# The start of the first expert: an earlier weight split, a third bank for the prompt rows, two gather waits

### What is the reference?

```python
def expert_choice_moe(h, w_router, w_gate, w_up, w_down):
    ...
    aff = jax.nn.softmax(jnp.matmul(xt, w_router, preferred_element_type=jnp.float32), axis=-1)
    cap = CAPACITY_FACTOR * t // N_EXPERTS
    gates, idx = lax.top_k(aff.T, cap)
    xe = xt[idx]
    hid = jax.nn.silu(jnp.einsum('ecd,edf->ecf', xe, w_gate)) * jnp.einsum('ecd,edf->ecf', xe, w_up)
    ye = jnp.einsum('ecf,efd->ecd', hid, w_down)
    contrib = (gates[..., None] * ye.astype(jnp.float32)).astype(h.dtype).reshape(-1, d)
    y = jnp.zeros_like(xt).at[idx.reshape(-1)].add(contrib)
    return y.reshape(b, l, d)
```

### What was edited?

VectorE no longer waits for both gathers before it makes the low part of the first weight chunk, but for a new semaphore `asked`, which GpSimd raises behind the issue of the second gather. For the first expert only (where `e` is a Python integer) the third batch of transposes goes to the bank `ps_y[:, 0]` and does not wait for the first low part of `x`. The condition of the wait for `xp` is written apart from that for `xs`. The three batches are turned by one call, with 8 fillers behind them where there were 5 and 5.

```diff
--- before.py
+++ after.py
@@ -1599,7 +1599,7 @@
     silu_done, hid_done, h_high, h_low = ph.sem("silu_done"), ph.sem("hid_done"), ph.sem("h_high"), ph.sem("h_low")
     xs_in, xp_in, s_added, p_added = (ph.pool_dma_sem(n) for n in ("xs_in", "xp_in", "s_added", "p_added"))
     x_turned, x_high, x_low = ph.sem("x_turned"), ph.sem("x_high"), ph.sem("x_low")
-    joined, scaled = ph.sem("joined"), ph.sem("scaled")
+    joined, scaled, asked = ph.sem("joined"), ph.sem("scaled"), ph.sem("asked")
     pool_order, tally = ph.sem("pool_order"), ph.sem("tally")
     XB = 3
 
@@ -1607,8 +1607,12 @@
 
         return xT[:, 4 * n:4 * n + 4, h, 0:CAP_S] if n < 2 else xT[:, :, h, CAP_S:CAP]
 
-    def x_psum(n):
-        return ps_t[:, n % 2, :].rearrange("p (k c) -> p k c", k=4 if n < 2 else 8)
+    def x_bank(e, n):
+
+        return ps_y[:, 0] if isinstance(e, int) and n == 2 else ps_t[:, n % 2]
+
+    def x_psum(e, n):
+        return x_bank(e, n).rearrange("p (k c) -> p k c", k=4 if n < 2 else 8)
 
     def banks(kind, c):
 
@@ -1697,6 +1701,7 @@
                 .then_inc(xs_in, 16)
             pool.indirect_dma_start(xp[:, :], None, h_rows, bass.IndirectOffsetOnAxis(ap=idx[0:CAP_P, 0:1], axis=0))\
                 .then_inc(xp_in, 16)
+            pool.sem_inc(asked, 1)
             pool.sem_inc(pool_order, 1)
             with pool.Fori(0, NE - 1) as e:
                 gather(e + 1, e + 1)
@@ -1719,7 +1724,7 @@
             def x_out(e, batches=range(XB)):
                 for n in batches:
                     act.wait_ge(x_turned, e * XB + n + 1)
-                    act.copy(x_slices(0, n), x_psum(n)).then_inc(x_high, 1)
+                    act.copy(x_slices(0, n), x_psum(e, n)).then_inc(x_high, 1)
 
             def pair_out(e, d):
 
@@ -1777,7 +1782,7 @@
             def x_out(e, batches=range(XB)):
                 for n in batches:
                     dve.wait_ge(x_high, e * XB + n + 1)
-                    dve.tensor_tensor(x_slices(1, n), x_psum(n), x_slices(0, n).bitcast(F32), ALU.subtract)\
+                    dve.tensor_tensor(x_slices(1, n), x_psum(e, n), x_slices(0, n).bitcast(F32), ALU.subtract)\
                        .then_inc(x_low, 1)
 
             def result(e, ps, step, n, b, cols):
@@ -1828,8 +1833,7 @@
             dve.sem_inc(summed, 2)
             dve.sem_inc(scaled, 1)
             topk.vector(dve)
-            dve.wait_ge(xs_in, 16)
-            dve.wait_ge(xp_in, 16)
+            dve.wait_ge(asked, 1)
             low(0, 0)
             x_out(0)
             for j in range(1, LOOK):
@@ -1841,16 +1845,18 @@
         @block.tensor
         def _(pe):
             def turn_x(e, batches=range(XB)):
+                first = isinstance(e, int)
                 if 0 in batches:
                     pe.wait_ge(xs_in, 16 * e + 16)
+                if (2 if first else 0) in batches:
                     pe.wait_ge(xp_in, 16 * e + 16)
                 for n in batches:
-                    if n == 2:
+                    if n == 2 and not first:
                         wait_alone(pe, x_low, e * XB + 1, tally)
                     for k in range(8 if n == 2 else 4):
                         kk = 4 * n + k if n < 2 else k
                         w, rows, src = (P, P, xs) if n < 2 else (CAP_P, CAP_P, xp)
-                        ins = pe.transpose(ps_t[:, n % 2, k * w:(k + 1) * w], src[:, kk * P:(kk + 1) * P],
+                        ins = pe.transpose(x_bank(e, n)[:, k * w:(k + 1) * w], src[:, kk * P:(kk + 1) * P],
                                            ident[0:rows, 0:rows])
                     ins.then_inc(x_turned, 1)
 
@@ -1906,10 +1912,8 @@
             pe.sem_inc(used, SPL)
             idle_bank = ps_g[:, 0, 0:P]
             topk.tensor(pe, idle_bank)
-            turn_x(0, range(XB - 1))
-            keep_busy(pe, idle_bank, ident, 5)
-            turn_x(0, [XB - 1])
-            keep_busy(pe, idle_bank, ident, 5)
+            turn_x(0)
+            keep_busy(pe, idle_bank, ident, 8)
             with pe.Fori(0, NE - 1) as e:
                 expert(e, False)
             expert(NE - 1, True)
```

### What did one profiled run look like?

One profiled execution on the slowest core, in us unless ns is written; L12 is line 12 of the kernel. 1 busy time (PEld: TensorE's weight loads), 2 busy tenths in 40 slices (PEclk: granted clock), 3 DMA queues, 4 the chain that ended last, 5 costly groups with the idle time before them and its releaser, 6 DMA issues. The chain is left out here.

```text
span 3947.4 us, 70746 instructions
## 1 busy us (share of the span) xinstructions
PE 3802.8 (96%) x24950; PEld 3570.8 (90%) x24950; DVE 2643.0 (67%) x5354; ACT 2096.3 (53%) x3837; POOL 854.5 (22%) x1367
## 2 busy tenths in 40 slices
PE   8999999999999889999999999999997999999998
PEld 7989989999987789999999989999886999999998
DVE  6565664676665677777777757777536777777775
ACT  6544554555552255565556556555323556655654
POOL 5132230333330011121111133323000111111112
PEclk9999999999999999999999999999898999999999
DMA  3000001122124378887788731000335788778874
GB/s 110 10 22 7 24 17 36 45 69 64 49 97 154 130 248 248 264 256 241 243 266 255 242 91 47 31 24 16 137 139 192 234 251 271 246 238 252 270 245 134
DMA packets 492025, 583.96 MB, mean 148 GB/s; under 512 B 21536, under 2 KB 447520, under 8 KB 491808
## 3 DMA queue, kind: packets, MB, share of 16 engines
q1 hardware_dynamic: 473952, 522.44, 41.1%
q0 software_dynamic: 15680, 50.34, 5.4%
q10 hardware_dynamic: 2176, 8.39, 0.5%
HBM read 514.89 MB, written 66.22 MB: 147 GB/s over the span
## 5 line engine op out<-in xcount | busy, mean ns | idle before, releaser
L1774 DVE TENSOR_TENSOR wl<-raw,wh 128x2048 fp32r<-128x2048 f32 x384 | 876.1, 2289 | 193.6 <-ACT wh L1717 175.0
L1717 ACT CAST wh<-raw 128x2048 fp32r<-128x2048 f32 x384 | 730.5, 1910 | 24.4 <-DMA raw<-in_w_gate 22.1
L1890 PE MATMUL ps_g<-xT,wh 128*128 128x384 f32 x2048 | 594.2, 356 | 0.3 <-DVE xT L1780 0.3
L1890 PE MATMUL ps_u<-xT,wh 128*128 128x384 f32 x2048 | 593.5, 356 | 0.0
L1892 PE MATMUL ps_g<-xT,wl 128*128 128x192 f32 x2048 | 477.5, 254 | 0.0
L1892 PE MATMUL ps_u<-xT,wl 128*128 128x192 f32 x2048 | 477.3, 254 | 0.0
L151 PE MATMUL psP<-ring_high,hTh 128*128 128x384 f32 (+1 forms) x1344 | 459.8, 342 | 12.5 <-DVE ring_low L826 6.3
L153 PE MATMUL psP<-ring_high,hTl 128*128 128x384 f32 (+1 forms) x1344 | 441.3, 328 | 0.0
L152 PE MATMUL psP<-ring_low,hTh 128*128 128x384 f32 (+1 forms) x1344 | 440.9, 328 | 0.0
L1080 PEld LDWEIGHTS psO<-V,pT 128*128 128x128 f32 x3456 | 421.4, 194 | 20.3 <-issue 10.2
L1080 PE MATMUL psO<-V,pT 128*128 128x64 f32 x3456 | 419.5, 274 | 4.9 <-ACT pT L759 3.0
(11 more groups left out here) (219 smaller groups left out, 7715.4 us busy)
## 6 DMA issues: line engine op xcount, KB each, us to landing
raw<-in_w_gate SPq DMA_DIRECT2D x128, 1024.0 KB, 5.7
raw<-in_w_up SPq DMA_DIRECT2D x128, 1024.0 KB, 5.8
raw<-in_w_down SPq DMA_DIRECT2D x128, 1024.0 KB, 8.3
xb<-in_x SPq DMA_DIRECT2D x72, 256.0 KB, 2.8
out_y<-yb SPq DMA_DIRECT2D x24, 512.0 KB, 2.6
h_rows<-hb SPq DMA_DIRECT2D x24, 512.0 KB, 3.0
ring_raw<-in_w_a SPq DMA_DIRECT2D x24, 384.0 KB, 3.8
xb<-in_x SPq DMA_DIRECT2D x12, 512.0 KB, 4.6
```

The lines of the kernel that those rows point to most:

```text
L1717: act.copy(wh[:, j % SPL], raw[:, j % RAW]).then_inc(w_high, 1)
L1774: dve.tensor_tensor(wl[:, j % SPL], raw[:, j % RAW], wh[:, j % SPL].bitcast(F32), ALU.subtract)\
L1890: both = lambda **fl: pe.matmul(ps[:, f, 0:2 * CAP], wh[:, j % SPL, k, fs], xT[:, k].rearrange("p h c -> p (h c)"), **fl)
```

### What were the times without the change?

| | us |
|---|---|
| median of 3 runs | 3950.07 (3949.24 to 3950.67) |
| profiled execution | 3949.25 |
| its span | 3947.4 |
| TensorE (PE) busy | 3802.8 (96%) |
| VectorE (DVE) busy | 2643.0 (67%) |
| ScalarE (ACT) busy | 2096.3 (53%) |
| GpSimd (POOL) busy | 854.5 (22%) |

### What did the forecast say?

The prediction took TensorE's first gate matmul in each expert stage to hang on the gathers and the chain behind them. Savings of 2.0 + 1.2 = 3.2 us from 3950.07 gave 3947.0 us, between 3943.5 and 3951.5.

### Faster or slower?

The kernel needs nearly the same time, 0.17% more.

| | before | after |
|---|---|---|
| median | 3949.07 us (3944.97 to 3950.67, 22 runs) | 3955.26 us (3951.28 to 3958.15, 22 runs) |
| profiled span | 3947.4 us | 3955.9 us |

The change made the kernel slower: the ratio of the times is 1.0017, 95% interval 1.0011 to 1.0023; the medians differ by 6.2 us.

The account below looks back on a forecast made before the run.

Parts of the forecast that it names:

- The start of the row transposes: First layer's expert stage: TensorE still starts turning the gathered rows at 1399.2 us, when both gathers have landed; no gain.
- The low part of the weights behind both gathers' issue, inside VectorE's idle time: First layer: VectorE makes the weights' low part from about 1395.8 us, within its idle 6.25 us.
- That the waits are not really split: Both expert stages: in the one call both gather waits stand ahead of all transposes, so TensorE starts no earlier.
- The shorter chain: First layer: transposes end near 1400.9, casts 1401.6, subtractions 1402.5 us, from a start at 1399.2.
- That the gate starts with the end of the chain: First gate matmul near 1402.6 us, 2.0 us earlier; second layer near 3030.4 us, 2.5 us earlier, behind eight fillers.
- The half clock: Second layer: first gate matmuls run at 1.2 GHz instead of 2.4 for about 2.5 us, giving back some 1.3 us.
- The strongest way to the other side: Low part running during the gathers slips landings by 3 us in each layer, giving 3953 us; no separate chance stated.
- That a gain is kept but does not grow: Behind the expert stage's start TensorE is busy without a gap, so the 3.2 us saved stays the same.

### Why was the prediction wrong?

The main cause of the 6.2 us is a weight load that the change sets free too early. VectorE's low part of the first weight chunk now runs while the rows are gathered; it releases a raw weight buffer, so a 1 MB load starts while GpSimd is still issuing the prompt rows' gather, and the two share the 16 DMA engines (from 1401.5 to 1407.2 us the gathers' queue took 45% of their time and the loads' queue 40%). The gather lands 6.5 us (first layer) and 7.0 us (second) after its issue instead of 4.3 and 4.4, and all of TensorE's work there waits for it. With this one load made to wait for the gather, and all else of the change kept, the kernel took 3949.12 us, beside 3948.61 for the kernel before. A variant executed beside these two, with the load left early and three fillers instead of eight, took 3954.49 us; the changed kernel took 3955.26.

The Trainium skill, "DMA: Bandwidth & Descriptors", section "Queues, rings and completion order", says that each DMA engine takes turns between its queues packet by packet. By that rule a gather overlapped by a load lands later, and so does the load; the trace agrees (6.5 instead of 4.3 us, and 7.8 instead of 5.0 us).

What the change did from TensorE's first transpose of the lists of chosen tokens to the first expert's result, in us, with `x` for the high and low parts of the gathered rows and "gate" for the first gate matmul:

| step | first layer | second layer |
|---|---|---|
| to the first row transpose (landing of the gathers) | +2.15 | +2.59 |
| from there until `x` is complete (the chain) | -1.71 | -1.23 |
| from there to the gate (the fillers) | +1.78 | +1.28 |
| from the gate to the first result | +1.58 | +0.27 |
| together | +3.80 | +2.91 |

The forecast had -2.0 and -2.5 us up to the gate, with the first line at nothing, and 0 and +1.3 us behind it. Point by point:

- **The start of the row transposes** was left at 1399.2 us, as before. This is the step that failed first and turned the sign. The forecast did not ask what the freed weight buffer starts. From the lists' transposes to the first transpose of the rows it took 10.93 and 11.32 us instead of 8.78 and 8.73.
- **The low part of the weights behind both gathers' issue, inside VectorE's idle time.** This failed too. It took for granted that a semaphore raised behind the second gather in GpSimd's program comes after that gather's issue. In the trace after, the subtraction starts at 1399.00, 0.04 us ahead of the first gather's record, where the forecast had it 2.6 us behind. So the load falls on the gather's issue.
- **That the waits are not really split** was right: no transpose starts before the prompt gather has landed.
- **The shorter chain**, from the start of the row transposes to the end of the last subtraction, forecast at 3.3 us, was right in kind: 3.46 us in the first layer (1407.20 to 1410.66), where it took 5.17 before (1399.18 to 1404.35). In the second layer, where the transposes already ran at the low clock, it took 4.33 us, where it had taken 5.56.
- **That the gate starts with the end of the chain** in the first layer, and 2.2 us behind the transposes in the second, failed. Five fillers are ten records in the rows of before, so eight are sixteen; I counted eight. TensorE had been idle 3.9 and 3.8 us, and the granted clock fell behind that: the sixteen took 3.78 us and held the gate until 2.0 us after `x` was complete in each layer. In the first layer that eats the whole gain of the chain. With three fillers it took 1.8 and 1.7 us less from the first row transpose to the gate.
- **The half clock** was forecast to cost 1.3 us, in the second layer alone. It came in the first, behind the longer wait: 22 matmuls instead of 28 in the gate's first 4 us, and 1.58 us more from the gate to the first result. In the second layer it cost only 0.27 us, since the kernel before had part of it there already (granted clock 0.81 in the gate's first 4 us, 0.74 after).
- **The strongest way to the other side** said that VectorE's work would slow GpSimd's and make the landings slip by 3 us in each layer, to 3953 us. The landings slipped by 2.2 and 2.6 us, but another carrier did most of it. A spare subtraction in the same place, which frees no buffer, delayed the landing by only 0.3 and 0.6 us. That 3953 lies near the measured 3955.26 is in part luck: it still counts a saving of 3.2 us that did not come.
- **That a gain is kept but does not grow** holds for the loss: from the second layer's first result to the end both kernels take 854.4 to 854.5 us.

What stays open: with the load held, the trace shows the two stretches 1.3 us shorter than before, and with both of VectorE's waits for the gathers put back 3.3 us shorter; the medians do not show it (ratios 1.0003 and 1.0002, about 3.5 us each way). Parts that the change leaves alone differ by up to 6 us between profiled executions, which is enough to hide it. In all five traces with changed code the lists' transposes of the first layer come 3.1 to 6.1 us later than in the one trace of the kernel before; whether the changed code has a part in that is not shown. Two things were not tried: a low part that waits for the sample rows alone, and one that really starts behind the second gather's issue. For the second an estimate from the traces is that its load would start near 1398.3 us (1395.8 + 2.36 for the subtraction + 0.16), only 0.7 us before the landing at 1399.0, so most of the collision would be gone.

### What carries over to other kernels?

Work moved earlier also releases its buffers earlier: follow each semaphore that it raises to the transfer that it starts, and look what short transfer, on which all else waits, is then on its way. If there is one, hold the large load behind it. Here one such wait took the loss away, and no run showed more than that in the median. And filler matmuls must be counted in records at the clock that will be granted: behind the longer wait sixteen of them took 3.78 us instead of 2.05 and held back the work that they were to prepare.

### What did the runs show of the hardware?

- A semaphore that GpSimd raises behind two indirect DMAs in its program let VectorE start at 1399.00, before the first gather's record had begun (1399.04) and 3.1 us before the second's had ended. In all four kernels that have this wait, and both layers, VectorE starts 0.02 to 0.04 us ahead of the first gather's record. So the semaphore does not mark that the gathers have been issued.
- A subtraction of 128x2048 float32 with both inputs in SBUF lengthened the issue of the 64-row gather from 0.92 to 1.56 us (second layer 1.68), and itself took 2.36 us instead of 2.29. The Trainium skill, "SBUF — State Buffer", section "Who interferes with whom", infers that such a `tensor_tensor` does not hold up descriptor generation; for these gathers the measurement differs, and it decides.
- Which of the two starts first matters. The next gather of sample rows took 3.03 to 3.04 us on GpSimd in the seven places where VectorE's subtraction of 128x2048 had started 0.09 us ahead of it, and 0.97 to 0.98 us in the five where it had not. This is the row of 3.03 us on which the other side of the forecast rested.
- From the row transposes to the gate TensorE's granted clock was 1.00 (2.4 GHz) in the five places where its idle time ahead of them had been 1.24 to 2.02 us, and 0.50 to 0.64 (1.2 GHz for most of the stretch) in the seven where it had been 2.72 to 4.71 us, in six kernels and two layers. Low-clock fillers also fill more of a wait: in the second layer of the kernel with the two waits put back the 36 fillers ahead of the transposes ran 6.72 us instead of 5.20, and the idle time was 1.24 us instead of 2.72.
